# The first tile's router product, moved into the middle of the last projection product

## The edit

In both output stages, the router product of tile 0 is issued after the fourth of the eight steps of tile 3's second-half product, where it stood before between the turns of tiles 1 and 2. It waits for the copies of tile 0 as before, and writes another bank than the product around it. Everything else keeps its order.

```diff
@@ turn_behind
                 if n >= 2:
                     turn_tile(stage, n - 2)
                 if n == NT - 1:
-                    route_tile(stage, n - 3)
                     turn_tile(stage, n - 1)
                     route_tile(stage, n - 2)
                     route_tile(stage, n - 1)
@@ halves
-                        product(banks[k][:, :], [(lhs[:, t, n * P:(n + 1) * P], w_[:, t, :]) for t in range(KD)])\
-                            .then_inc(out_mm, 1)
+                        for t in range(KD):
+                            mm = nc.tensor.matmul(banks[k][:, :], lhs[:, t, n * P:(n + 1) * P], w_[:, t, :],
+                                                  start=(t == 0), stop=(t == KD - 1))
+                            if half_ == 1 and n == NT - 1 and t == KD // 2 - 1:
+                                route_tile(name, 0)
+                        mm.then_inc(out_mm, 1)
```

## The computation

```python
x = layer_norm(ALPHA * x + mix @ w_o[l], ln_g[l, 0], ln_b[l, 0])
aff = sigmoid(x @ router_w)            # 16 experts
sel = aff + router_b                   # best group of four, then its two best experts
...
y = y + gates[:, e:e+1] * ((silu(x @ w_gate[e]) * (x @ w_up[e])) @ w_down[e])
x = layer_norm(ALPHA * x + y, ln_g[l, 1], ln_b[l, 1])
```

## Baseline

| | |
|---|---|
| time, median of 3 runs | 1888.76 us (1887.88 to 1890.32) |
| the profiled execution's own time | 1892.87 us |
| its span | 1891.2 us |
| TensorE busy, share of the span | 1838.3 us, 97% |
| VectorE busy, share of the span | 814.6 us, 43% |
| ScalarE busy, share of the span | 439.8 us, 23% |
| chain that ended last, TensorE's share | 92% |
| mean granted TensorE clock | 0.987 |

### Profiler output for the unedited kernel

How to read it: one execution, slowest core, us unless ns; L and a number is a source line. 1 busy time by engine, 2 the same in 40 slices (tenths; PEclk the granted TensorE clock), 3 DMA queues, 4 the chain that set the end, 5 groups by cost and what they waited for, 6 DMA issues and landing times.

```text
span 1891.2 us, 24448 instructions
## 1 busy us (share of the span) xinstructions
PE 1838.3 (97%) x10178; PEld 963.7 (51%) x10178; DVE 814.6 (43%) x1830; ACT 439.8 (23%) x937; POOL 94.0 (5%) x119
## 2 busy tenths in 40 slices
PE   8999999999999999999999999999999999999997
PEld 5444478888744446445546333334635546333332
DVE  5756364456578433125535100005687645100005
ACT  4223012232200013125501111113247501111112
POOL 0001000000000000000000200001011000200001
PEclk9999999999999999999998999999999997999999
DMA  4103522222344342200145899996112144899994
GB/s 176 67 23 120 225 76 72 76 89 89 118 174 175 127 177 89 89 1 14 54 172 196 334 425 416 412 400 240 45 45 101 46 167 172 322 423 417 413 404 175
DMA packets 75711, 347.83 MB, mean 184 GB/s; under 512 B 7064, under 2 KB 18344, under 8 KB 63184
## 3 DMA queue, kind: packets, MB, share of 16 engines
q1 hardware_dynamic: 61344, 296.69, 40.4%
q0 software_dynamic: 11232, 38.30, 5.4%
q10 hardware_dynamic: 3024, 11.25, 1.5%
HBM read 322.60 MB, written 23.09 MB: 183 GB/s over the span
## 4 chain that ended last, share of the span: by engine, by line
PE 92%; DVE 4%; ACT 2%; issue 1%; DMA 0%; ACTq 0%; DVEq 0%
PE psum L1440 26%; PE psum L745 22%; PE psum L1048 14%; PE psum L1139 7%; PE psum L993 4%; PE psum L1308 3%; PE psum L1349 2%; PE psum L1324 2%; PE psum L1251 2%; PE psum L1287 1%; PE psum L1422 1%; PE psum L1535 1%; PE psum L757 1%; PE psum L1466 1%; PE psum L1595 1%
## 5 line engine op out<-in xcount | busy, mean ns | idle before, releaser
L1440 PE MATMUL psum<-ring,scratch 128*32 128x512 f32 x3840 | 503.7, 593 | 3.0 <-DVE scratch L2850 1.6
L1440 PEld LDWEIGHTS psum<-ring,scratch 128*32 128x32 f32 x3840 | 140.2, 110 | 281.0 <-issue 272.8
L745 PE MATMUL psum<-ring,xT 128*128 128x512 f32 (+2 forms) x448 | 168.2, 533 | 0.7 <-PE psum L745 0.5
L745 PE MATMUL psum<-xT,ring 128*128 128x256 f32 (+1 forms) x496 | 160.9, 484 | 2.9 <-ACT xT L1713 1.8
L1048 PE MATMUL psum<-xT,ring 128*128 128x256 f32 x704 | 156.7, 380 | 3.3 <-PE psum L1048 2.7
L2848 DVE TENSOR_TENSOR scratch<-psum,scratch 128x512 f32<-128x512 f32 x24 | 16.6, 691 | 305.0 <-PE psum L1440 305.0
L1048 PEld LDWEIGHTS psum<-xT,ring 128*128 128x128 f32 x704 | 132.7, 190 | 25.4 <-issue 7.2
L745 PEld LDWEIGHTS psum<-xT,ring 128*128 128x128 f32 x496 | 93.3, 190 | 67.5 <-issue 60.4
L1440 PE MATMUL psum<-xT,scratch 128*32 128x512 f32 x768 | 127.0, 593 | 0.0
L745 PEld LDWEIGHTS psum<-ring,xT 128*128 128x128 f32 x448 | 79.7, 190 | 85.8 <-issue 77.6
L1048 PE MATMUL psum<-ring 128*128 128x256 f32 x528 | 117.6, 379 | 1.8 <-issue 1.8
(11 more groups left out here) (431 smaller groups left out, 2135.5 us busy)
## 6 DMA issues: line engine op xcount, KB each, us to landing
ring<-in_moe_w_gate SPq DMA_DIRECT2D x28, 2048.0 KB, 10.6
ring<-in_moe_w_up SPq DMA_DIRECT2D x28, 2048.0 KB, 13.3
ring<-in_moe_w_down SPq DMA_DIRECT2D x24, 2048.0 KB, 12.1
ring<-in_w_up SPq DMA_DIRECT2D x11, 2048.0 KB, 7.7
ring<-in_w_down SPq DMA_DIRECT2D x20, 1024.0 KB, 6.5
xT<-in_moe_w_down SPq DMA_DIRECT2D x8, 2048.0 KB, 11.1
expert_rows<-scratch ACTq DMA_DIRECT2D x20, 512.0 KB, 11.0
ring<-in_even_w_in SPq DMA_DIRECT2D x4, 2048.0 KB, 7.8
```

The costliest lines, as they stand in the source:

```text
L745: mm = nc.tensor.matmul(out_, lhsT, rhs, start=(j == 0), stop=(j == len(pairs) - 1))
L1440: mm = nc.tensor.matmul(bank[r, :], lhsT[:, t, r], w_[:, t, c0:c0 + 512], start=(t == 0), stop=(t == nk - 1))
```

## On the chip

The kernel needs nearly the same time, 0.30% more.

The kernel takes 1896.44 us after the change (median of 20 runs, 1891.83 to 1897.96) against 1889.99 us before (20 runs, 1887.85 to 1892.9). The ratio is 1.0030, with a 95% interval of 1.0023 to 1.0036: slower by about 5.7 us (4.3 to 6.8). The medians themselves lie 6.45 us apart, the means 5.57 us (1895.59 and 1890.02).

What follows compares the result with a forecast made beforehand. The prediction took a chain through other engines, started by the last projection's end, to set the end, with TensorE's queue full. Adding 2 x 1.8 = 3.6 us, nothing removed, it forecast 1892.4 us, range 1889.8 to 1895.0 us.

Steps and rivals of the forecast that it cites:

- The product was off the path in its old place, and the hole it leaves is only waited through: Between two turns, tile 0's router product (1.86 us) ran while TensorE would have waited for ScalarE's copies anyway.
- The moved product's input is there in the middle of the projection, no stall, and each stage pays about 1.8 us: Last projection: tile 0's copies end near 987.2, half the projection near 987.7; 1.86 us less about 0.1 us overlap is paid.
- The clock may add or take a microsecond or two: Router products of both output stages: a clock drop coming earlier or later against them adds or takes a microsecond or two.
- the sum: Both output stages: 2 x 1.8 = 3.6 us added, nothing removed from the path.
- The later dense work could keep the clock up through both pairs, which would give back 4.3 us: Router pairs of both stages: 2 x 3.72 us in place of 5.19 and 6.59, ending at 1888.1 us.
- The predicted 1892.4 us, at most 1895.0: Whole kernel: slower by 0.19%, range 1889.8 to 1895.0 us; chance of slower by over 0.2% 0.46.

## Looking back

### Why the prediction was half right

**The main cause is shown: a product that cost nothing in a wait now lengthens the work that starts the wait.** The router product of the first token tile used to run while TensorE waited for ScalarE's copies anyway. Inside the last projection it delays the residual, the statistics, the root, the copies and all routing behind them. In the traces the projection's part of the chain of waits grew from 6.88 to 8.67 us, 1.79 us in each of two output stages, 3.6 us in all. That is the larger part of the measured loss of 5.7 us (4.3 to 6.8); the rest goes with the clock, as told below. A delay of the same size with nothing moved (four dense matmuls of unused result in the middle of the projection) gave the changed kernel's time, 1895.86 against 1895.90 us (1890.77 us for the kernel before beside them); leaving the moved product in and making it a second time in its old place cost nothing on top, 1894.25 us.

- *The product was off the path in its old place, and the hole it leaves is only waited through.* Right. TensorE idles for 1.79 us there after the change. The wait ends with copies that stand in ScalarE's order behind the root of the last tile, which waits for the last projection. With the copies of tile 1 put ahead of that root, the changed kernel took 1890.45 us against 1890.20 us of the kernel before beside it (ratio 0.9996, 0.9987 to 1.0005). The Trainium skill says in "TensorE: Matmul & The Clock Gate", section "Architectural detail: the array is 16× 32×32, not 1× 128×128", that ScalarE's queue is strictly first in, first out; the trace agrees: the copies sat behind a root whose input came 8.36 us after ScalarE's last work, though their own tile had been turned by about 993.5 us and they began at 995.07 us.
- *The moved product's input is there in the middle of the projection, no stall, and each stage pays about 1.8 us.* Right: no idle time stands before the moved product, and 1.79 us were paid per stage.
- *The clock may add or take a microsecond or two.* This is the step that failed. The clock stood in the range as an error of either sign, and the sum put it at nothing. The measured loss is 5.7 us (4.3 to 6.8), so about 2 us lie beyond the 3.6 us; when the changed kernel was measured again beside 32 runs of the kernel before, the means were 4.8 us apart, 1.3 us beyond. How large the clock's term is in the changed kernel is shown: with dense work in the idle stretch the two pairs of router products took 3.74 and 3.75 us in place of 5.0 to 6.8 us, and the kernel 1891.98 us, 3.9 us less. The 20 runs of the changed kernel fall in line with it: those at a mean granted clock of 0.990 to 0.992 took 1891.8 to 1893.6 us, those at 0.986 to 0.989 took 1895.1 to 1898.0 us, and 14 of 20 were of the second kind.
- *The later dense work could keep the clock up through both pairs, which would give back 4.3 us.* It did not: the clock fell inside both pairs of the profiled execution. Dense work on unused data, put between the last turn and the pair, did just that, and even so the kernel was not faster than before (ratio 1.0007, 0.9998 to 1.0016). The 4.3 us were also read from an execution of the kernel before that ran 2.9 us above its median; a typical run probably had less to give back (only that one was traced).
- *The predicted 1892.4 us, at most 1895.0.* Right in its direction and in the moved work, wrong in size: 1896.44 us. Of the 4.0 us between them, 1.2 us are the start of the sum, which was the median of three runs (1888.76 us, against 1889.99 us for 20); the other 2.8 us are what the medians lost beyond the 3.6 us.

The runs whose clock is on record, 31 of the changed kernel and 47 of the kernel before, bear out this split when they are sorted by their mean granted clock. At 0.986 and 0.987 the 12 runs of the changed kernel took on average 3.9 us more than the 10 of the kernel before; at 0.990 to 0.992 it is 3.2 us (9 and 21 runs), near the 3.6 us of the sum; at 0.988 and 0.989 it is 5.3 us (10 and 16 runs). A straight line of time against clock puts the change at 4.0 us at equal clock, of 4.8 us between the means. More of the changed kernel's runs were at a low clock: 20 of 31 at 0.988 or less, against 15 of 47. The clock is measured together with the time here, so this sorts the loss and does not explain it.

What stays open is why the changed kernel runs at the lower clock more often. The idle stretch is not shown to be the cause: the kernel with the dense delay has none ahead of the pair and lost as much. In the profiled executions the drop did not come sooner with it either: 5.9 and 4.4 us after the end of the last projection in the kernel before, 4.5 and 6.2 us with the dense delay, 4.1 and 6.0 us in the changed kernel. Twice the delay (eight dense matmuls in the middle of the projection of the kernel before) cost 6.6 us (4.2 to 9.3), near its own 7.0 us, so nothing shows that the extra grows with the delay. That fits a drop of the clock against which a shifted stage falls by chance, but no run tells how.

### What to carry to other kernels

Before moving work out of a gap, find what ends the gap: if it is a chain that starts with the work into which you move it, the move lengthens the chain and the gap stays. Here the move became harmless, though not useful, together with a change of that wait: two copies put ahead of a root on ScalarE, 1890.45 us against 1890.20 us. When small products follow a dense stretch, read their length in more than one execution, as a drop of the clock inside them can be worth as much as the change: here a pair took 3.74 to 6.82 us.

### What the runs showed of the hardware

The granted clock fell 4.1 and 6.0 us after the end of the last projection in the two stages of one execution of the changed kernel, while TensorE was working on the pair (read from windows of 0.1 us). The idle stretch was not needed for it: in the kernel before, TensorE had idled 0.15 us between the start of the first stage's last projection and the drop at 997.0 us, 2.0 us into the pair. The low stretch then reached beyond the pairs. Over both stages it lasted 30.7 us in the traces of the kernel before, of the changed kernel and of the dense delay, 20.5 us with the copies put ahead of the root, and 17.1 us with dense work in the idle stretch. The 16 router matmuls take 1.86 us at the upper level and 3.60 us at the lower, eight turns about 1.05 and 1.95 us. The Trainium skill, "TensorE: Matmul & The Clock Gate", section "What's actually happening", says that activity releases the throttle and that the window over which it is watched "doesn't reset when your kernel starts", so that the point of change varies; the traces agree as far as the drop, too, came at different distances from the same work.

Work of 1.89 us on unused data, put into an idle stretch of each stage, saved 3.9 us: in its trace the 64 small matmuls behind it in the two stages ran at the upper level and took 7.49 us, against 11.55 us in a trace of the changed kernel run beside it.
